# A one-core encoder layer with a grouped MoE: router logits from raw rows with centred weights, ln1's bias added by transfers, and expert weights held behind the first gather

## The edit

The raw rows `x1` are transposed instead of the normalised ones, and the router's weights are multiplied by `ln1_g` and centred (each column's mean over the features is subtracted), so that logits times `rstd` plus a constant row are the logits of before. The eight 128-feature chunks go to four groups of 32 output columns of TensorE, a pair of tiles (256 tokens) at a time, and a matmul with `fold` adds the four groups. `x1` is centred and multiplied by `ln1_g` in one VectorE pass, multiplied by `rstd` on ScalarE, and `ln1_b` is added by an accumulating transfer issued on GpSimd. The blank of `xg` comes from the zeroed scratch by two transfers instead of a GpSimd memset. Of the six weight units that followed the stores of `x1`, three are issued between the stores, and the rest wait for the first gather. The selection's small VectorE operations are put in another order with finer waits, the lists lose one step, the TensorE fillers change in number and place, and the first expert starts with the products that need only high halves.

```diff
 # SyncE
-                sp.wait_ge(*filled(("x1T", TT - 1, 1)))
-                for t in range(TT):
-                    sp.wait_ge(x1_ready[t], 1)
-                    sp.dma_start(x1_dram[tokens_of(t), :], x1[:, t, :]).then_inc(x1_stored, 16)
+                sp.wait_ge(unit_used, U_MOE)
+                for q in range(2):
+                    sp.dma_start(xg[:, q, :], y_dram[tokens_of(q), :]).then_inc(xg_blank, 16)
+                store_x1(0)
+                store_x1(1)
+                sp.wait_ge(weighted, TT)
+            elif j == U_MOE + 3 * MORE + 3:
+                store_x1(2)
+                store_x1(3)
+                sp.wait_ge(gathered[0], 16)
 # ScalarE
-            for half in range(2):
-                cols = slice(half * 512, (half + 1) * 512)
-                act.activation(x1n[t][:, cols], x1[:, t, cols], ACT.Identity, scale=rstd[:, t:t + 1],
-                               bias=mu_rstd[:, t:t + 1]).then_inc(normalised, 1)
+            act.wait_ge(weighted, t + 1)
+            act.activation(x1[:, t, :], x1[:, t, :], ACT.Copy, scale=rstd[:, t:t + 1]).then_inc(normalised, 1)
...
+        copy_x1T(0)
+        copy_x1T(1)
         normalise(0)
         normalise(1)
+        copy_x1T(2)
+        copy_x1T(3)
+        copy_parts(0)
+        copy_parts(1)
         normalise(2)
+        act.wait_ge(logits_ready, 1)
+        act.activation(r_s[:]..., r_sb[:]..., ACT.Sigmoid).then_inc(scored, 1)
         normalise(3)
         cast_hi(U_MOE)
 # VectorE
-            dve.tensor_tensor(x1[:, t, :], x1n[t], ln1_g[:], ALU.mult).then_inc(scaled, 1)
-            dve.wait_ge(scaled, t + 1)
-            dve.tensor_tensor(x1[:, t, :], x1[:, t, :], ln1_b[:], ALU.add).then_inc(x1_ready[t], 1)
+            dve.wait_ge(*filled(("x1T", t, 1)))
+            dve.scalar_tensor_tensor(out=x1[:, t, :], in0=x1[:, t, :], scalar=mv[:, t, 0:1], in1=ln1_g[:],
+                                     op0=ALU.subtract, op1=ALU.mult).then_inc(weighted, 1)
...
-        dve.tensor_tensor(r_sb[:], scores, per_tile(b_router[:]), ALU.add).then_inc(dve_step, 1)
-        dve.tensor_copy(r_s[:], scores).then_inc(frees("r_s"), 1)
+        dve.tensor_tensor(r_sb[:], bank("r_s")..., rstd[:]..., ALU.mult).then_inc(frees("r_s"), 1)
+        dve.wait_ge(*drained("r_s"))
+        dve.tensor_tensor(r_sb[:], r_sb[:], per_tile(router_row[:]), ALU.add).then_inc(logits_ready, 1)
+        dve.wait_ge(scored, 1)
+        dve.tensor_tensor(r_sb[:], r_s[:], per_tile(b_router[:]), ALU.add).then_inc(dve_step, 1)
 # GpSimd
-        for t in range(TT):
-            root(1, t)
+        def bias_x1(t):
+            pool.wait_ge(normalised, t + 1)
+            pool.dma_start(x1[:, t, :], A["ln1_b"][0].partition_broadcast(P), accum_op=ALU.add).then_inc(
+                x1_ready[t], 16)
+        root(1, 0)
+        root(1, 1)
+        root(1, 2)
+        bias_x1(0)
+        root(1, 3)
+        for t in range(1, TT):
+            bias_x1(t)
...
         pool.wait_ge(x1_stored, 16 * TT)
-        pool.memset(xg[:], 0.0).then_inc(pool_step, 1)
+        pool.wait_ge(xg_blank, 16 * 2)
         gather(0, 0, 0)
 # TensorE
-            for c in range(DC):
-                o = pe.matmul(bank(("router", t))[0:EXPERTS, tokens_of(t)], w_routed[:, c, :],
-                              x1T[:, c, tokens_of(t)], start=c == 0, stop=c == DC - 1)
+            for c in range(DC):
+                rows = slice(32 * (c % 4), 32 * (c % 4) + 32)
+                o = pe.matmul(bank(("router", pair))[rows, cols], w_centred[:, c, :], x1T[:, c, cols],
+                              start=c < 4, stop=c >= 4)
...
         turn_x1(0)
+        turn_x1(1)
         mix_out(3)
-        turn_x1(1)
-        route(0)
-        turn_x1(2)
-        route(1)
-        turn_x1(3)
-        turn_scores(0)
-        route(2)
-        turn_scores(1)
-        route(3)
-        turn_scores(2)
-        turn_scores(3)
+        turn_x1(2)
+        turn_x1(3)
+        route(0)
+        route(1)
+        turn_logits(0)
+        turn_logits(1)
-        keep_busy(7)
+        keep_warm(4)
...
-        pe.wait_ge(routed, 1)
+        keep_busy(5)
+        pe.wait_ge(info_ready, 3)
         joint_slots(0, 0)
+        keep_busy(3)
         joint_slots(1, 1)
-        keep_busy(10)
+        keep_busy(16)
         turn_xg(0, 0, 0)
-        for k in range(4):
+        # unit 0 by hand: high and low weights times high rows first, low rows after
+        for k in range(1, 4):
             hidden(M_H1, 0, 0, U_MOE + k, k)
```

More of the change, by code:

```diff
@@ L151, in plan_banks @@
             b.use(("x1T", t, h), 2 * t + h)
-    for t in range(TT):
-        b.use(("router", t), t)
+    for pair in range(2):
+        b.use(("router", pair), pair)
     b.use("r_s", 4)
@@ L248, in encoder_layer @@
     x1T = sb(lower, "x1T", [DC, T])
-    scoresT = sb(lower, "scoresT", [T])
+    logit_parts = sb(lower, "logit_parts", [T])
     lower.close()
@@ L256, in encoder_layer @@
     ln1_g = sb(residual, "ln1_g", [D])
-    ln1_b = sb(residual, "ln1_b", [D])
+    past_ln1_g = sb(residual, "past_ln1_g", [D])
     b_o = sb(residual, "b_o", [D])
@@ L261, in encoder_layer @@
     residual.close()
[L262 to L265, removed]
     moe = ExitStack()
@@ L268, in encoder_layer @@
     normal = ExitStack()
-    x1n_early = sb(normal, "x1n_early", [2, D])
+    w_centred = sb(normal, "w_centred", [DC, 32])
+    w_sums = sb(normal, "w_sums", [2, EXPERTS])
+    router_row = sb(normal, "router_row", [EXPERTS])
+    fold = sb(normal, "fold", [EXPERTS])
     normal.close()
@@ L275, in encoder_layer @@
     b_router = sb(moe, "b_router_in", [EXPERTS])
-    w_routed = sb(moe, "w_routed", [DC, EXPERTS])
-    router_col = sb(moe, "router_col", [1])
+    w_biased = sb(moe, "w_biased", [DC, EXPERTS])
     before_r = sb(moe, "before_r", [P], F32R)
@@ L288, in encoder_layer @@
     r_top = sb(moe, "r_top", [TT, 4, 4])
-    token_one = sb(moe, "token_one", [TT])
+    token_less = sb(moe, "token_less", [TT])
     g_sum = sb(moe, "g_sum", [TT, 4])
@@ L304, in encoder_layer @@
     list_gate = sb(moe, "list_gate", [EXPERTS])
-    list_none = sb(moe, "list_none", [2, 4])
     list_base = sb(moe, "list_base", [2, 4])
@@ L400, in encoder_layer @@
     ln2_loaded = sem("ln2_loaded")
+    weighted = sem("weighted")
     normalised = sem("normalised")
-    scaled = sem("scaled")
+    columns_summed = sem("columns_summed")
+    router_centred = sem("router_centred")
+    logits_ready = sem("logits_ready")
+    scored = sem("scored")
     x1_ready = [sem(f"x1_ready{t}") for t in range(TT)]
@@ L406, in encoder_layer @@
     selected = sem("selected")
+    weighed = sem("weighed")
+    counted = sem("counted")
+    info_ready = sem("info_ready")
     routed = sem("routed")
@@ L411, in encoder_layer @@
     rows_ready = sem("rows_ready")
+    xg_blank = sem("xg_blank")
     gathered = [sem(f"gathered{q}") for q in range(2)]
@@ L507, in encoder_layer @@
     conv_vare, conv_rstd, conv_newton = conv_ln[:, 0, :], conv_ln[:, 1, :], conv_ln[:, 2, :]
-    x1n = [x1n_early[:, 0, :], x1n_early[:, 1, :], x1n_late[:, 0, :], x1n_late[:, 1, :]]
     def column(at):
@@ L552, in _, with store_x1 @@
     def _(sp):
+        def store_x1(t):
+            sp.wait_ge(x1_ready[t], 16)
+            sp.dma_start(x1_dram[tokens_of(t), :], x1[:, t, :]).then_inc(x1_stored, 16)
         def load(j, source, n, per=0, i=None):
@@ L905, in copy_x1T, with copy_parts @@
                          bank(name)[:].rearrange("p (c n) -> p c n", c=4)).then_inc(frees(name), 1)
[L907 to L913, removed]
+        def copy_parts(pair):
+            cols = slice(256 * pair, 256 * pair + 256)
+            act.wait_ge(*filled(("router", pair)))
+            act.copy(logit_parts[:, cols], bank(("router", pair))[:, cols]).then_inc(frees(("router", pair)), 1)
+        copy_x1T(0)
+        copy_x1T(1)
         normalise(0)
         normalise(1)
-        copy_x1T(0)
+        copy_x1T(2)
+        copy_x1T(3)
+        copy_parts(0)
+        copy_parts(1)
         normalise(2)
-        copy_x1T(1)
+        act.wait_ge(logits_ready, 1)
+        act.activation(r_s[:].rearrange("p t g e -> p (t g e)"), r_sb[:].rearrange("p t g e -> p (t g e)"),
+                       ACT.Sigmoid).then_inc(scored, 1)
         normalise(3)
[L921 to L924, removed]
         cast_hi(U_MOE)
-        score(2)
-        score(3)
         cast_hi(U_MOE + 1)
@@ L1418, in add_mixed, with weigh_x1, per_chunk @@
             step()
-        def scale_x1(t):
-            dve.wait_ge(normalised, 2 * t + 2)
-            dve.tensor_tensor(x1[:, t, :], x1n[t], ln1_g[:], ALU.mult).then_inc(scaled, 1)
-            dve.wait_ge(scaled, t + 1)
-            dve.tensor_tensor(x1[:, t, :], x1[:, t, :], ln1_b[:], ALU.add).then_inc(x1_ready[t], 1)
+        def weigh_x1(t):
+            dve.wait_ge(*filled(("x1T", t, 1)))
+            dve.scalar_tensor_tensor(out=x1[:, t, :], in0=x1[:, t, :], scalar=mv[:, t, 0:1], in1=ln1_g[:],
```

(184 more changed lines are left out.)

## What the kernel has to compute

```python
x = layer_norm(ALPHA * x + token_mixer(x, ...), ln1_g, ln1_b)
s = sigmoid(x @ w_router)                              # 512 x 16
sb = (s + b_router).reshape(-1, 4, 4)
group_score = top_k(sb, 2)[0].sum(-1)
gmask = argmax(group_score)[:, None] == arange(4)      # best group of four experts
_, idx = top_k(where(gmask, sb, -inf), 2)              # two experts in it
w = s[idx] / sum(s[idx])
y = sum over experts e:  gates[:, e] * ((silu(x @ w_e1[e]) * (x @ w_e3[e])) @ w_e2[e])
out = layer_norm(ALPHA * x + y, ln2_g, ln2_b)
```

## The kernel as it stood

| what | value |
|---|---|
| time, median of 3 runs (lowest to highest) | 773.29 us (771.44 to 774.88) |
| time of the profiled execution | 773.12 us |
| its span on the core | 771.3 us |
| busy: PE, VectorE, ScalarE, GpSimd | 738.6 us (96%), 604.6 us (78%), 437.1 us (57%), 73.1 us (9%) |
| 448 to 452 us: PE busy, TensorE clock granted | 2.92 of 4.00 us, 1.00 |
| 452 to 456 us | 2.28 of 4.00 us, 1.00 |
| 456 to 460 us | 1.02 of 4.00 us, 0.80 |
| 460 to 464 us | 4.00 of 4.00 us (fillers), 0.50 |
| 464 to 468 us | 2.99 of 4.00 us, 0.85 |
| 500 to 520 us: PE busy; DMA moved | 20.00 of 20.00 us; 388 GB/s |

### One profiled run, no edit

How to read it: one execution, slowest core, us unless ns; L and a number is a source line. 1 busy time by engine, 2 the same in 40 slices (tenths; PEclk the granted TensorE clock), 3 DMA queues, 4 the chain that set the end, 5 groups by cost and what they waited for, 6 DMA issues and landing times.

```text
span 771.3 us, 10746 instructions
## 1 busy us (share of the span) xinstructions
PE 738.6 (96%) x3564; PEld 611.4 (79%) x3564; DVE 604.6 (78%) x814; ACT 437.1 (57%) x597; POOL 73.1 (9%) x95
## 2 busy tenths in 40 slices
PE   4999999999999999999999969999999999999993
PEld 3888877888888888888888857888888888888882
DVE  5699977776578857434357888999999999999987
ACT  5522145657322335522322356888888888888884
POOL 5000000000000000000011111111111111110314
PEclk9999999999999999999999989999999999999997
DMA  9744657232343452332388587999999999999693
GB/s 296 240 98 99 206 151 210 60 110 86 109 134 110 111 164 80 110 109 82 109 282 322 191 299 229 348 388 382 382 390 379 397 393 376 393 389 382 178 209 116
DMA packets 137633, 175.53 MB, mean 228 GB/s; under 512 B 15434, under 2 KB 75574, under 8 KB 137574
## 3 DMA queue, kind: packets, MB, share of 16 engines
q1 hardware_dynamic: 129040, 154.95, 59.1%
q0 software_dynamic: 7616, 19.34, 8.4%
q10 hardware_dynamic: 934, 0.69, 0.3%
HBM read 164.06 MB, written 19.11 MB: 237 GB/s over the span
## 4 chain that ended last, share of the span: by engine, by line
PE 84%; DVE 8%; ACT 2%; DMA 2%; SPq 2%; issue 1%; POOL 0%; ACTq 0%; DVEq 0%; POOLq 0%
PE bank L1934 25%; PE bank L1936 25%; PE bank L1935 25%; PE bank L2226 3%; DMA raw<-in_w_in_dram 2%; DVE w_lo L1117 2%; SPq L613 1%; DVE conv L1187 1%; DVE conv_odd L1187 1%; PE bank L1929 1%; PE bank L2152 1%; PE bank L1998 1%; DMA x_in<-in_x_prompt_dram 1%; PE bank L1970 1%; PE bank L2191 1%
## 5 line engine op out<-in xcount | busy, mean ns | idle before, releaser
L1117 DVE TENSOR_TENSOR w_lo<-raw,w_hi 128x1024 fp32r<-128x1024 f32 x103 | 125.2, 1222 | 78.4 <-ACT w_hi L733 78.3
L733 ACT CAST w_hi<-raw 128x1024 fp32r<-128x1024 f32 x103 | 107.0, 1047 | 102.3 <-PE bank L1936 98.4
L1934 PE MATMUL bank<-xT_hi,w_hi 128*128 128x512 f32 x352 | 138.8, 394 | 2.9 <-DVE xT_lo L1155 1.8
L1936 PE MATMUL bank<-xT_hi,w_lo 128*128 128x512 f32 x352 | 137.7, 391 | 0.0
L1935 PE MATMUL bank<-xT_lo,w_hi 128*128 128x512 f32 x352 | 137.7, 391 | 0.0
L1934 PE MATMUL bank<-w_hi,xgT_hi 128*128 128x512 f32 x198 | 80.2, 405 | 1.0 <-issue 1.0
L1934 PEld LDWEIGHTS bank<-xT_hi,w_hi 128*128 128x128 f32 x352 | 66.5, 189 | 17.1 <-issue 3.5
L1936 PEld LDWEIGHTS bank<-xT_hi,w_lo 128*128 128x128 f32 x352 | 66.5, 189 | 14.1
L1936 PE MATMUL bank<-w_hi,xgT_lo 128*128 128x512 f32 x198 | 77.5, 392 | 0.0
L1935 PE MATMUL bank<-w_lo,xgT_hi 128*128 128x512 f32 x198 | 77.1, 390 | 0.0
L1935 PEld LDWEIGHTS bank<-xT_lo,w_hi 128*128 128x128 f32 x352 | 66.4, 189 | 13.4
(11 more groups left out here) (307 smaller groups left out, 1512.1 us busy)
## 6 DMA issues: line engine op xcount, KB each, us to landing
raw_more<-in_w_e_dram SPq DMA_DIRECT2D x48, 512.0 KB, 6.0
raw<-in_w_e_dram SPq DMA_DIRECT2D x48, 512.0 KB, 7.0
raw_late<-in_w_e_dram SPq DMA_DIRECT2D x48, 512.0 KB, 6.2
raw_rows<-in_w_e_dram SPq DMA_DIRECT2D x48, 512.0 KB, 7.1
raw<-in_w_in_dram SPq DMA_DIRECT2D x28, 512.0 KB, 6.6
raw<-in_w_gate_dram SPq DMA_DIRECT2D x24, 512.0 KB, 3.7
y_scratch<-zeros SPq DMA_DIRECT2D x8, 512.0 KB, 5.2
raw<-in_w_o_dram SPq DMA_DIRECT2D x8, 512.0 KB, 3.8
```

The lines of the kernel that those rows point to most:

```text
L733: act.copy(hi_slot(j), raw_slot(j)).then_inc(hi_cast, 1)
L1117: dve.tensor_tensor(lo_slot(j), raw_slot(j), hi_slot(j).bitcast(F32), ALU.subtract).then_inc(lo_cast, 1)
L1934: pe.matmul(out, hi_l, hi_r, start=start, stop=False)
L1936: return pe.matmul(out, lo_l, hi_r, start=False, stop=stop)
```

## Expected

With TensorE busy once the first expert runs, its first matmul (467.14 us) bounds the gain: gather released 2 to 3 us earlier, gather 4 not 4.82, high-half start 0.4; sum 3 to 4.5, taken 3.7, giving 769.6 us (765.5 to 773.5).

## On the chip

The kernel now needs 0.94% more time.

| what | before | after |
|---|---|---|
| time, median (lowest to highest) | 773.29 us (771.44 to 774.88) | 780.64 us (778.34 to 781.00) |
| ratio after to before, 95% interval | | 1.0094 (1.0078 to 1.0109) |
| span of the profiled execution | 771.3 us | 778.8 us |
| first list of tokens written | 459.09 us | 452.15 us |
| first gather issued | 460.17 us | 467.89 us |

What follows compares the result with a forecast made beforehand.

Steps and rivals of the forecast that it cites:

- The first expert's start: First expert's first matmul, at 467.14 us before: the change is worth what it moves this, taken as 3.7 us.
- The list comes earlier: Router and selection before the first gather: the first list, written at 459.09 us before, would come near 454 us.
- the four column groups running side by side: Router products on TensorE: about a quarter of the time, logits reaching VectorE some 5 us before 450.94 us.
- The stores become what releases the gather: First gather: the stores of x1, not the list, would release it, 2 to 3 us before 460.17 us.
- The bias transfer: Tile 3's accumulating transfer of ln1_b, after scaling near 447.5 us: about 5 us with latency and other tiles' transfers.
- The last store: Tile 3's store of x1, behind three weight units: it would land at 457 to 458.5 us.
- The gather without weights beside it: First gather, from issue to the transposes: 4 us expected where it took 4.82 us before.
- the high-half start: First expert beginning with products that need only high halves: saves about 0.4 us.
- Weights held back cost nothing: Weight units that wait for the first gather: no cost, as the ring is some twenty units ahead.
- The way to the other side: Slower case: column groups one after another, crowded queues, gather at 463, about 776 us; over 0.5% slower had chance 0.12.

## Afterwards

### Why the prediction was wrong

The prediction forecast 3.7 us off and 769.6 us, as the first expert would start earlier; the time rose to 780.64 us, outside its range. The first expert's start did decide most of it: 5.77 of the 7.5 us between the profiled spans. The rest came after the start, where the prediction had put nothing. The main cause of the rise is that `ln1_b` is added by four accumulating transfers, which stand in one queue ahead of the stores of `x1`: with that alone undone, the bias added by VectorE and all else as changed, the kernel took 770.36 us, 10.28 us less (some 9 us when each is set against the kernel before in its own runs, 773.29 and 772.39 us), and was faster than before (ratio 0.9976, 0.9966 to 0.9986).

- **The list comes earlier: right, and more than said.** The prediction had the four column groups running side by side and the list near 454 us. The trace has all the router's products in 2.07 us, where four blocks of 1.92 us stood before (7.68 / 2.07 = 3.7 times), the logits reaching VectorE at 444.95 and not 450.94 us, and the list at 452.15 and not 459.09 us. The Trainium skill's page "TensorEngine Tiling (Array Packing)", section "Theoretical Speedup", gives up to four times for an operand of at most 32 columns; this trace's 3.7 is within that, though each product also spans 256 tokens where it spanned 128, and no run here separates the two.
- **The stores become what releases the gather: right.** They landed at 466.94 us, and the gather was issued at 467.89 us.
- **The bias transfer: this step failed.** The prediction took about 5 us for the last one "with latency and the other tiles' transfers". It took 11.63 us, from its issue at 447.06 us to its landing at 458.69 us. The pace of 2.48 us that it read for one such transfer was near the measured one (2.68 us between the first two landings). The step left out that four such transfers stand in one queue: 5 us are two paces, but when the last was issued, none of the three before it had landed. The first landed only at 449.0 us, 8.8 us after its issue: its queue moved nothing until 444.5 us, while the engines moved the two 512 KB blanks of `xg`; no run moved the blanks, so what they cost is not shown by itself. After the blanks the queue filled the engines at 197 GB/s. Moving the weights away changed the last transfer only to 11.25 us; making the transfers plain copies of the same bytes, without the sum, brought it to 7.84 us and the time to 776.48 us.
- **The last store: mis-sized too.** The prediction had it land at 457 to 458.5 us; it landed at 466.94 us. The late bias is 6.6 us of that. The store's own 8.23 us, where the prediction's terms (scaled near 447.5 us, 5 us for the bias) leave 4.5 to 6, come from the three weight units that were issued just ahead of it because the stores before it were late; with those units behind the gather it took 3.45 us, and the time was 775.28 us, 5.4 us less (3.4 us by the ratios to the kernel before, 1.0094 and 1.0050). That isn't a cost of the units alone: with the bias on VectorE they stood in the same place, and the stores landed in 2.6 to 4.1 us. The first two stores had no weights ahead of them and took 7.9 us or more as well: from 446 to 452 us the bias transfers filled the engines and the stores' queue moved nothing, though the first store had been issued at 449.01 us.
- **The gather without weights beside it: right.** From issue to the transposes it took 3.23 us, where 4.82 us stood before and 4 were forecast. The first matmul followed the transposes' start by 1.79 and not 2.15 us, near the 0.4 us forecast for the high-half start.
- **Weights held back cost nothing: right.** From the next list's matmuls to the end the changed kernel took 298.3 us (778.8 - 480.51), and the kernel before 298.6 us (771.3 - 472.71).
- **The clock was left out of the sum.** TensorE had nothing from 457.2 to 471.1 us, the granted clock fell to 0.50 (1.2 of 2.4 GHz), and it was still 0.50 from 472 to 476 us. With fillers up to the gather's landing the same first piece of work took 5.59 and not 7.60 us, so the trace puts 2.0 us of the loss there. The timed ratios of that run, 1.0090 against 1.0094, are too close to confirm it.
- **The way to the other side.** The prediction's sentence on a slower kernel had crowded queues, a gather at 463 us and 776 us, with column groups that run one after another as a condition. The crowding came without that condition, and was larger: the gather was issued at 467.89 us.

The profile before held the price of standing in such a queue. Its eight accumulating 512 KB transfers near the end, whose pace of 2.48 us the prediction took, have this row (out<-in, count, KB each, median us from issue to landing):

```profile
x<-y_scratch POOLq DMA_DIRECT2D x8, 512.0 KB, 9.7
```

What accumulation adds is read from two runs that differ in it alone, both with the weight units behind the gather: for the same bytes 11.3 against 7.4 us of all 16 engines, 1.5 times. Against other transfers it is about double: with accumulation the software queue had all 16 engines busy and moved 197 GB/s, and weights and stores at the same share had moved 393 GB/s in the kernel before. The Trainium skill's page "Collectives: The Full Stack", section "The bandwidth ceiling: the fold count and why AG ≠ RS ≠ AR", says of the adding step of a collective that "the add needs two source reads", and puts it at half of a copy's rate. No run here shows the reads themselves; the ratio to weights and stores, 393 to 197, agrees with a half, and the 1.5 times for the same bytes falls short of it.

It stays open why even a plain transfer took 7.54 us at this place, with the DMA engines at a share of 0.67 from 448 to 452 us, and why the first store, issued at 446.90 us in that run, moved nothing until 451 us. With plain copies and with the weight units behind the gather the kernel came to the time before, 772.23 against 772.60 us, and the bias on VectorE gained 2.0 us on its own kernel before.

### What to carry to other kernels

Here a VectorE pass of 1.2 us that was given to an accumulating transfer became a link of 7.4 to 11.6 us, and behind the last one a store of 8.23 us and a gather of 3.18 us added up in a chain while TensorE waited. Sum a queue's work from the moment of its first transfer to the last landing, in the order in which it stands there, and not by one transfer's pace; the time from issue to landing, 9.7 us in the kernel before, already holds the wait in the queue. Look also at what TensorE does in the new longest wait. With nothing to do for 14 us it came back at the half clock, which added 2.0 us in the trace. Fillers that outlast the wait cost too: with the bias on VectorE the gather had landed by 461.13 us, and sixteen fillers at a granted clock of 0.50 kept TensorE until 463.10 us. No run gave that version fewer fillers.

### What the runs showed of the hardware that was not expected

GpSimd's small operations on one column took longer while VectorE passed over operands of 1024 columns in SBUF. The root of one tile's variance took 0.55 us while VectorE stood idle, and nearly three times that under the VectorE pass that centres `x1` and multiplies it by `ln1_g` (timeline of the changed kernel):

```profile
439.36 0.55 POOL L1806 TENSOR_TENSOR moments<-moments 128x1 f32<-128x1 f32 x1 [4.39 <-DVE moments L1485]
441.77 2.47 DVE L1434 SCALAR_TENSOR_TENSOR x<-x,mv,ln_g 128x1024 f32<-128x1024 f32 x2
441.95 1.52 POOL L1806 TENSOR_TENSOR moments<-moments 128x1 f32<-128x1 f32 x1 [0.78 <-DVE moments L1485]
```

It cost nothing here, since the logits were the later of the two that VectorE needed, but with the bias on VectorE, where the passes run on for longer, two such operations, of 1.52 and 1.89 us, stand on the chain that ended last. That the passes are the cause is read from the overlap; no run moved them apart.
